# Expert loop of a mixture-of-experts trunk: gate e, up e, down e-1 on TensorE, y copied out by ScalarE, expert weights stored by the megabyte

## The chip, the cores and the metric

One core of a Trainium2 chip runs the whole program. The metric is the device time of the kernel in microseconds; lower is better. The engines are named PE (TensorE), DVE (VectorE), ACT (ScalarE), POOL (GpSimd) and SP (SyncE, which issues most DMAs here).

## What is computed

A decoder trunk of two layers over 1024 tokens of width 1024. Each layer has a mixer, then a mixture of experts, then a gated per-layer embedding. The change concerns the experts alone: each token goes to 2 of 32 experts, and an expert is a SwiGLU with a hidden width of 512, in float32.

```python
def expert_block(args):
    x_blk, e = args
    return (jax.nn.silu(x_blk @ w_gate[e]) * (x_blk @ w_up[e])) @ w_down[e]
# D_MODEL = 1024, D_EXPERT = 512, N_EXPERTS = 32, DEPTH = 2, SEQ = 1024, TOP_K = 2
```

## The kernel before, in words

Each engine runs one program written out by hand; semaphores tie them together. In each layer the tokens are normed, routed on the chip (`route_dve`, `route_pe`), and their normed rows are written to `xn_dram`. Then the class `Moe` runs one block of 128 token rows for each of the 32 experts. Tokens beyond 128 of an expert go through the `beyond_*` methods afterwards; in the profiled execution those loops do not run.

**Weights.** An expert has 6 MB: gate, up and down, each in two halves ("units") of 1 MB, 128 partitions x 2048 floats. SP (`load`, L1302) puts each unit into one of six ring slots, as soon as DVE has finished with the unit six before (`unit_dve`). To multiply in float32 with fp32r operands, each unit is split: ACT makes `hi` (L1354, a rounding copy), DVE makes `lo` = unit - hi (L1357). `hi` and `lo` have four slots (`SPLIT`), so ACT's split of a unit waits until PE has used the unit four before (`s_use`). `unit` (L1282) numbers the units in the order of use, `w_src` (L1293) gives their place in memory, `steps` (L1321) SP's order.

**Products.** A product of one unit is 12 matmuls of 128 x 512 (`product`, L1373; lines L1391 to L1393: hi*hi, lo*hi, hi*lo), so gate, up and down have 24 each. The input x of an expert is gathered by POOL (L1520) into one of two buffers, transposed by PE into PSUM banks 0 and 1 (L1370, 8 transposes), and split into `xh` by ACT (L1441) and `xl` by DVE (L1484). The hidden product `hm` = SiLU(gate) * up is made by DVE (L1491) from ACT's SiLU (`sg`, L1452) and PSUM bank 3; PE transposes it into bank 4 (L1414, 4 transposes), ACT makes `hh` (L1455), DVE `hl` (L1498). Down writes banks 5 and 6; ACT copies out the first 512 columns of y (L1467), DVE the other 512 (L1511); POOL scatters y to `y_dram` (L1525) after both, and issues the gather for a later expert behind that scatter.

**Order.** `over_loop` (L1334) runs the steps 0 and 1, then 28 more as a loop of two steps per turn, then 30, 31 and 32. Each engine's step e, in program order:

- PE: gate e; transposes of hm of e-1; transposes of x of e+1; down e-1; up e.
- ACT: d0, d1 (hi of down e-1, halves 0 and 1), u0, SiLU e, hh of e-1, xh of e+1, u1, g0 and g1 of e+1, y of e-1.
- DVE: hm of e-1, lo of d0, d1, u0, then hl of e-1, xl of e+1, lo of u1, g0, g1, y of e-1.
- SP: loads of gate e, down e-1, up e.

The last expert's y goes out by scatter, and then the combination of the experts (L1651, L1658) and the next stage begin. The memory layout before is the model's own: a unit of gate or up is 8 KB out of each 16 KB row of a partition (L1297), the same for down (L1295).

Of the kernel before, what the change touches and what calls it, by code (L numbers as in the profile page):

```python
# [30 lines left out]
P = 128  # L31
# [68 lines left out]
def program(nc, A, out):  # L100
    with ExitStack() as ctx:
# [917 lines left out]
        class Moe:  # L1019
# [4 lines left out]
            def __init__(self, l, ready):  # L1024
# [62 lines left out]
                self.s_ya, self.s_yd = S("y_act", E), S("y_dve", E)  # L1087
# [194 lines left out]
            def unit(self, e, what, half):  # L1282
# [8 lines left out]
                return 4 + 6 * (e - 1) + {"g": 0, "d": 2, "u": 4}[what] + half  # L1291

            def w_src(self, e, what, half):  # L1293
                if what == "d":
                    w = A["w_down"][self.l].rearrange("e (p q) n -> e p (q n)", q=F // P)  # L1295
                else:
                    w = A["w_gate" if what == "g" else "w_up"][self.l].rearrange("e (p k) n -> e p (k n)", k=KD)  # L1297
                if isinstance(e, int):
                    return w[e, :, half * UNIT:(half + 1) * UNIT]
                return w[bass.ds(e, 1), :, half * UNIT:(half + 1) * UNIT].rearrange("a p c -> (a p) c")  # L1300
# [20 lines left out]
            def steps(self, e):  # L1321
# [5 lines left out]
                return [(e, "g"), (e - 1, "d"), (e, "u")]  # L1327
# [69 lines left out]
            def pe(self, pe):  # L1397
# [6 lines left out]
                def step(e, r):  # L1404
# [11 lines left out]
                    if r + 1 < E:  # L1416
                        self.x_transpose(pe, e + 1, r + 1)
                    if r >= 1:
                        pe.wait_ge(*self.s_hl(e))
                        if not isinstance(e, int) or e >= 2:  # L1420
                            pe.wait_ge(*self.s_ya(e - 1))
                            pe.wait_ge(*self.s_yd(e - 1))
                        for half in range(2):
                            self.product(pe, bank(5, 2), hs, e - 1, r - 1, "d", half, half == 0, half == 1)
                    if r < E:
                        for half in range(2):
                            self.product(pe, bank(3), xs(r), e, r, "u", half, half == 0, half == 1)
# [8 lines left out]
            def act(self, act):  # L1436
# [6 lines left out]
                def step(e, r):  # L1443
                    if r >= 1:
                        for half in range(2):
                            self.split(act, e - 1, r - 1, "d", half)
                    if r < E:
                        self.split(act, e, r, "u", 0)
# [9 lines left out]
                    if r < E:  # L1458
                        self.split(act, e, r, "u", 1)
                        if r + 1 < E:  # L1460
                            for half in range(2):
                                self.split(act, e + 1, r + 1, "g", half)
                    if r >= 1:
# [3 lines left out]
                        act.activation(self.y[:, (r - 1) % 2, 0:512], bank(5), ACT.Copy).then_inc(self.s_ya.sem, 1)  # L1467
# [4 lines left out]
                x_hi(0, 0)  # L1472
                self.over_loop(act, step)
# [774 lines left out]
```

## Time and profile before

| | |
|---|---|
| median of 3 runs | 2741.37 us (2740.85 to 2744.39) |
| profiled execution, span | 2743.1 us |
| PE busy (matmul) | 2416.0 us, 88% |
| DVE busy | 1656.9 us, 60% |
| ACT busy | 1292.2 us, 47% |
| POOL busy | 248.5 us, 9% |
| DMA queue of SP | 473.64 MB, 47.3% of 16 engines |
| HBM read | 511.36 MB |
| expert stage of layer 0 | about 745 to 1378 us |
| expert stage of layer 1 | about 1938 to 2573 us |

How to read it: the shares are over the whole span, in which the expert stages are 46%; inside them all engines are busier than the shares say. Matmuls are pipelined: one of 128 x 512 is shown as 0.39 us long, but the next begins 0.227 us after it, so starts, not durations, tell what a row of matmuls takes. "Idle before" names how long an engine stood still ahead of a group of instructions, and what ended that. The granted clock is TensorE's: 1.00 stands for 2.4 GHz, 0.50 for 1.2 GHz.

### The profile page before, as it was taken

To read this page: it belongs to the slowest core of one execution; us is meant where nothing else is said; L and a number is where in the kernel's file an instruction comes from. 1 tells how busy PE (TensorE), PEld (TensorE's weight loads), DVE (VectorE), ACT (ScalarE), POOL (GpSimd) and SP (SyncE) were. 2 spreads that over 40 slices of the span, in tenths; PEclk is the share of its full clock that TensorE was granted. 3 is DMA by queue.
4 is the path that set the end of the run, shared out by engine and by line. 5 is a ranking of instruction groups with operands and counts; after the bars stand their busy time and mean duration, and the time that the engine had idled before them with its cause. 6 is when DMAs were issued, how large, how long until landed. Compare 5 with 4: busy or idle time off the path is not lost.

```text
span 2743.1 us, 28991 instructions
## 1 busy us (share of the span) xinstructions
PE 2416.0 (88%) x10524; PEld 1806.3 (66%) x10524; DVE 1656.9 (60%) x1470; ACT 1292.2 (47%) x1275; POOL 248.5 (9%) x183
## 2 busy tenths in 40 slices
PE   7999899989499999999859899796799999999778
PEld 3344466677277777777728687684577777777456
DVE  4042255533588888888754424425788888888464
ACT  2100133332177777777542333311577777777342
POOL 0000000000011111111010000000111111111110
PEclk9999999989799999999979899898899999999889
DMA  3100001000489999999651232104699999999411
GB/s 140 46 23 11 3 7 77 1 0 32 184 328 349 357 348 359 355 354 353 230 217 39 77 108 75 43 1 161 243 351 350 355 353 349 353 346 352 187 67 69
DMA packets 92963, 524.92 MB, mean 191 GB/s; under 512 B 18369, under 2 KB 19649, under 8 KB 39393
## 3 DMA queue, kind: packets, MB, share of 16 engines
q1 hardware_dynamic: 70112, 473.64, 47.3%
q0 software_dynamic: 22784, 50.37, 4.9%
q8 instruction: 45, 0.74, 0.1%
q14 instruction: 22, 0.17, 0.0%
HBM read 511.36 MB, written 46.14 MB: 203 GB/s over the span
## 4 chain that ended last, share of the span: by engine, by line
PE 68%; DVE 21%; issue 6%; DMA 3%; ACT 2%; DVEq 0%; SPq 0%; POOLq 0%; ACTq 0%; POOL 0%
DVE m__lo L1357 12%; PE banks L1391 9%; PE banks L588 9%; PE banks L1393 9%; PE banks L1392 9%; PE banks L1863 7%; PE banks L431 5%; PE banks L432 4%; PE banks L433 4%; PE banks L563 3%; PE banks L823 2%; PE banks L858 2%; DVE m__hl L1498 2%; DMA p_rows<-y_dram 1%; PE banks L843 1%
## 5 line engine op out<-in xcount | busy, mean ns | idle before, releaser
L1357 DVE TENSOR_TENSOR m__lo<-ring,m__hi 128x2048 fp32r<-128x2048 f32 x384 | 867.9, 2289 | 131.0 <-ACT m__hi L1354 131.0
L1354 ACT ACTIVATE m__hi<-ring 128x2048 fp32r<-128x2048 f32 x384 | 735.5, 1918 | 284.4 <-PE banks L1393 257.1
L1391 PE MATMUL banks<-m__hi,m__xh 128*128 128x512 f32 x1024 | 402.4, 393 | 9.7 <-DVE m__lo L1357 4.9
L1393 PE MATMUL banks<-m__hi,m__xl 128*128 128x512 f32 x1024 | 401.2, 392 | 0.0
L1392 PE MATMUL banks<-m__lo,m__xh 128*128 128x512 f32 x1024 | 401.2, 392 | 0.0
L1391 PE MATMUL banks<-m__hi,m__hh 128*128 128x512 f32 x512 | 209.3, 409 | 94.9 <-DVE m__hl L1498 94.9
L588 PE MATMUL banks<-mix_xt,ring 128*128 128x512 f32 (+1 forms) x576 | 248.7, 593 | 1.6 <-ACT mix_xt L293 0.8
L1391 PEld LDWEIGHTS banks<-m__hi,m__xh 128*128 128x128 f32 x1024 | 193.9, 189 | 51.8 <-DVE m__lo L1357 5.8
L1393 PEld LDWEIGHTS banks<-m__hi,m__xl 128*128 128x128 f32 x1024 | 193.9, 189 | 40.8
L1392 PEld LDWEIGHTS banks<-m__lo,m__xh 128*128 128x128 f32 x1024 | 194.2, 190 | 40.2
L1392 PE MATMUL banks<-m__lo,m__hh 128*128 128x512 f32 x512 | 202.4, 395 | 0.0
L1393 PE MATMUL banks<-m__hi,m__hl 128*128 128x512 f32 x512 | 202.3, 395 | 0.0
L588 PEld LDWEIGHTS banks<-mix_xt,ring 128*128 128x128 f32 (+1 forms) x576 | 106.4, 186 | 143.1 <-issue 142.1
L1391 PEld LDWEIGHTS banks<-m__hi,m__hh 128*128 128x128 f32 x512 | 97.7, 191 | 125.5 <-DVE m__lo L1357 88.2
L1525 POOL DMA_INDIRECT y_dram<-m__y,idx_y x64 | 64.8, 1012 | 1041.5 <-DVE m__y L1511 1007.7
L1520 POOL DMA_INDIRECT m__xg<-xn_dram,idx_x x64 | 140.5, 2196 | 150.7 <-DVE idx_x L1279 100.5
L431 PE MATMUL banks<-p_hi,p_xh 128*128 128x512 f32 x256 | 104.8, 409 | 31.4 <-DVE ring_lo L400 31.4
L649 DVE TENSOR_TENSOR mix_yt<-banks,mix_yt 128x512 f32<-128x512 f32 x8 | 5.2, 687 | 202.4 <-ACT mix_yt L626 202.4
L431 PE MATMUL banks<-out_hi,out_xh 128*128 128x512 f32 x256 | 104.1, 407 | 14.0 <-DVE out_xl L410 14.0
L1393 PEld LDWEIGHTS banks<-m__hi,m__hl 128*128 128x128 f32 x512 | 97.8, 191 | 21.3
L1392 PEld LDWEIGHTS banks<-m__lo,m__hh 128*128 128x128 f32 x512 | 98.0, 191 | 18.7
L886 ACT ACTIVATE mix_yt<-banks,mix_lrow 128x128 f32<-128x128 f32 (+3 forms) x64 | 47.4, 741 | 130.7 <-DVE mix_lrow L912 130.7
(284 smaller groups left out, 3602.5 us busy)
## 6 DMA issues: line engine op xcount, KB each, us to landing
ring<-w_gate SPq DMA_DIRECT2D x128, 1024.0 KB, 7.3
ring<-w_up SPq DMA_DIRECT2D x128, 1024.0 KB, 7.9
ring<-w_down SPq DMA_DIRECT2D x128, 1024.0 KB, 8.4
p_rows<-y_dram POOLq DMA_DIRECT2D x16, 1024.0 KB, 9.7
ring<-w_in_o SPq DMA_DIRECT2D x16, 1024.0 KB, 5.1
xn_dram<-m_r_xn SPq DMA_DIRECT2D x16, 512.0 KB, 2.6
ring<-w_ple_gate SPq DMA_DIRECT2D x8, 1024.0 KB, 10.9
ring<-w_in_e SPq DMA_DIRECT2D x10, 768.0 KB, 5.9
```

The costliest lines, as they stand in the source:

```text
L431: pe.matmul(bank(4 + c), x_hi, w_hi, start=(k == 0), stop=False)
L432: pe.matmul(bank(4 + c), x_hi, w_lo, start=False, stop=False)
L433: ins = pe.matmul(bank(4 + c), x_lo, w_hi, start=False, stop=(k == KD - 1))
L563: ins = pe.matmul(dst[0:w, :], wh[:, b, first + k * step:first + k * step + w], rank[:, k, hf * 512:(hf + 1) * 512], start=(k == 0), stop= ...
L588: ins = pe.matmul(bank(g % 8)[po:po + m, :], lhs, xt0[:, k, hf * 512:(hf + 1) * 512], start=(k == 0), stop=(k == KD - 1))
L1354: eng.activation(self.hi[:, slot, :], src, ACT.Copy).then_inc(self.s_hi.sem, 1)
L1357: eng.tensor_tensor(self.lo[:, slot, :], src, self.hi[:, slot, :].bitcast(F32), ALU.subtract)\
L1391: pe.matmul(o, xhk, wh_, start=st, stop=False)
L1392: pe.matmul(o, xhk, wl_, start=False, stop=False)
L1393: ins = pe.matmul(o, xlk, wh_, start=False, stop=en)
L1520: return pool.indirect_dma_start(rows, None, xn_dram, bass.IndirectOffsetOnAxis(ap=idx, axis=0), bounds_check=T - 1, oob_is_err=False)
L1863: ins = pe.matmul(bank(self.SETS[panel] + j), stay, move, start=(k == 0 and m == 0), stop=(k == KD - 1 and m == 2))
```

## The change

Four things are changed, all in `Moe` and in the host's layout of the weights:

1. PE's order in a step becomes gate e, transposes of hm and x, **up e, down e-1**; SP's loads and the numbering of the units follow it.
2. The splits and small operations move on ACT and DVE: u0 and u1 of expert e+1 are split in step e behind g0 and g1 of e+1 (u1 behind y on ACT), d0 first and d1 behind xh and xl, and `hm` of e is made in step e, behind g0 of e+1, with a new wait on the hidden transposes (`s_htr`).
3. y is copied out of PSUM by ACT in one instruction of 1024 columns; `s_yd` is gone, and DVE's copy with it.
4. `_expert_units` stores each unit of 1 MB in one piece, 128 rows of 8 KB. The loads past the 32 blocks (`beyond_sp`) become two of 1 MB where there was one of 2 MB.

```diff
@@ -1084,7 +1084,7 @@
                 self.s_hi, self.s_use = S("w_hi", 6 * E), S("w_used", 6 * E)
                 self.s_sg, self.s_hm = S("silu", E), S("hidden", E)
                 self.s_htr, self.s_hh, self.s_hl = S("h_transposed", E), S("h_hi", E), S("h_lo", E)
-                self.s_ya, self.s_yd = S("y_act", E), S("y_dve", E)
+                self.s_ya = S("y_act", E)
 
                 self.s_of, self.s_ow, self.s_oi, self.s_ox, self.s_op, self.s_oa, self.s_od, self.s_oy = (
                     Count(sem(f"beyond{l}_{n}"), 0)
@@ -1288,16 +1288,13 @@
                         return 4 + 6 * (E - 1) + half
                 if isinstance(e, int) and e == 0:
                     return {"g": 0, "u": 2}[what] + half
-                return 4 + 6 * (e - 1) + {"g": 0, "d": 2, "u": 4}[what] + half
+                return 4 + 6 * (e - 1) + {"g": 0, "u": 2, "d": 4}[what] + half
 
             def w_src(self, e, what, half):
-                if what == "d":
-                    w = A["w_down"][self.l].rearrange("e (p q) n -> e p (q n)", q=F // P)
-                else:
-                    w = A["w_gate" if what == "g" else "w_up"][self.l].rearrange("e (p k) n -> e p (k n)", k=KD)
+                w = A[{"g": "w_gate", "u": "w_up", "d": "w_down"}[what]][self.l, half]
                 if isinstance(e, int):
-                    return w[e, :, half * UNIT:(half + 1) * UNIT]
-                return w[bass.ds(e, 1), :, half * UNIT:(half + 1) * UNIT].rearrange("a p c -> (a p) c")
+                    return w[e]
+                return w[bass.ds(e, 1)].rearrange("a p n -> (a p) n")
 
             def load(self, sp, e, r, what, half):
                 u, ur = self.unit(e, what, half), self.unit(r, what, half)
@@ -1324,7 +1321,7 @@
                     return [(e, "g"), (e, "u")]
                 if isinstance(e, int) and e == E:
                     return [(e - 1, "d")]
-                return [(e, "g"), (e - 1, "d"), (e, "u")]
+                return [(e, "g"), (e, "u"), (e - 1, "d")]
 
             def sp(self, sp):
                 self.over_loop(sp, lambda e, r: [self.load(sp, x, rx, w, hf)
@@ -1415,16 +1412,15 @@
                         ins.then_inc(self.s_htr.sem, 1)
                     if r + 1 < E:
                         self.x_transpose(pe, e + 1, r + 1)
+                    if r < E:
+                        for half in range(2):
+                            self.product(pe, bank(3), xs(r), e, r, "u", half, half == 0, half == 1)
                     if r >= 1:
                         pe.wait_ge(*self.s_hl(e))
                         if not isinstance(e, int) or e >= 2:
                             pe.wait_ge(*self.s_ya(e - 1))
-                            pe.wait_ge(*self.s_yd(e - 1))
                         for half in range(2):
                             self.product(pe, bank(5, 2), hs, e - 1, r - 1, "d", half, half == 0, half == 1)
-                    if r < E:
-                        for half in range(2):
-                            self.product(pe, bank(3), xs(r), e, r, "u", half, half == 0, half == 1)
 
                 self.x_transpose(pe, 0, 0)
                 self.over_loop(pe, step)
@@ -1442,10 +1438,8 @@
 
                 def step(e, r):
                     if r >= 1:
-                        for half in range(2):
-                            self.split(act, e - 1, r - 1, "d", half)
+                        self.split(act, e - 1, r - 1, "d", 0)
                     if r < E:
-                        self.split(act, e, r, "u", 0)
                         act.wait_ge(*self.s_use(self.used(e, "g")))
                         if not isinstance(e, int) or e >= 1:
                             act.wait_ge(*self.s_hm(e))
@@ -1455,21 +1449,26 @@
                         act.activation(self.hh[:], bank(4), ACT.Copy).then_inc(self.s_hh.sem, 1)
                     if r + 1 < E:
                         x_hi(e + 1, r + 1)
-                    if r < E:
-                        self.split(act, e, r, "u", 1)
-                        if r + 1 < E:
-                            for half in range(2):
-                                self.split(act, e + 1, r + 1, "g", half)
+                    if r >= 1:
+                        self.split(act, e - 1, r - 1, "d", 1)
+                    if r + 1 < E:
+                        for half in range(2):
+                            self.split(act, e + 1, r + 1, "g", half)
+                        self.split(act, e + 1, r + 1, "u", 0)
                     if r >= 1:
                         act.wait_ge(*self.s_use(self.used(e - 1, "d")))
                         if not isinstance(e, int) or e >= 3:
                             act.wait_ge(*self.s_yst[(r - 1) % 2](self.stored(e - 3, r - 3)))
-                        act.activation(self.y[:, (r - 1) % 2, 0:512], bank(5), ACT.Copy).then_inc(self.s_ya.sem, 1)
+                        act.activation(self.y[:, (r - 1) % 2, :], bank(5, 2), ACT.Copy).then_inc(self.s_ya.sem, 1)
+                    if r + 1 < E:
+                        self.split(act, e + 1, r + 1, "u", 1)
 
                 act.wait_ge(*self.s_tab(1))
                 for half in range(2):
                     self.split(act, 0, 0, "g", half)
                 x_hi(0, 0)
+                for half in range(2):
+                    self.split(act, 0, 0, "u", half)
                 self.over_loop(act, step)
 
             def stored(self, e, r):
@@ -1486,33 +1485,32 @@
 
                 def step(e, r):
                     if r >= 1:
-                        dve.wait_ge(*self.s_use(self.used(e - 1, "u")))
-                        dve.wait_ge(*self.s_sg(e))
-                        dve.tensor_tensor(self.hm[:], self.sg[:], bank(3), ALU.mult).then_inc(self.s_hm.sem, 1)
-                        for half in range(2):
-                            self.split(dve, e - 1, r - 1, "d", half)
-                    if r < E:
-                        self.split(dve, e, r, "u", 0)
-                    if r >= 1:
+                        self.split(dve, e - 1, r - 1, "d", 0)
                         dve.wait_ge(*self.s_hh(e))
                         dve.tensor_tensor(self.hl[:], bank(4), self.hh[:].bitcast(F32),
                                           ALU.subtract).then_inc(self.s_hl.sem, 1)
                     if r + 1 < E:
                         x_lo(e + 1, r + 1)
+                    if r >= 1:
+                        self.split(dve, e - 1, r - 1, "d", 1)
+                    if r + 1 < E:
+                        self.split(dve, e + 1, r + 1, "g", 0)
                     if r < E:
-                        self.split(dve, e, r, "u", 1)
-                        if r + 1 < E:
-                            for half in range(2):
-                                self.split(dve, e + 1, r + 1, "g", half)
-                    if r >= 1:
-                        dve.wait_ge(*self.s_use(self.used(e - 1, "d")))
-                        if not isinstance(e, int) or e >= 3:
-                            dve.wait_ge(*self.s_yst[(r - 1) % 2](self.stored(e - 3, r - 3)))
-                        dve.tensor_copy(self.y[:, (r - 1) % 2, 512:1024], bank(6)).then_inc(self.s_yd.sem, 1)
+                        dve.wait_ge(*self.s_use(self.used(e, "u")))
+                        dve.wait_ge(*self.s_sg(e + 1))
+                        if not isinstance(e, int) or e >= 1:
+                            dve.wait_ge(*self.s_htr(e))
+                        dve.tensor_tensor(self.hm[:], self.sg[:], bank(3), ALU.mult).then_inc(self.s_hm.sem, 1)
+                    if r + 1 < E:
+                        self.split(dve, e + 1, r + 1, "g", 1)
+                        for half in range(2):
+                            self.split(dve, e + 1, r + 1, "u", half)
 
                 for half in range(2):
                     self.split(dve, 0, 0, "g", half)
                 x_lo(0, 0)
+                for half in range(2):
+                    self.split(dve, 0, 0, "u", half)
                 self.over_loop(dve, step)
 
             def gather(self, pool, idx, rows):
@@ -1531,7 +1529,6 @@
 
                 def store(e):
                     pool.wait_ge(*self.s_ya(e + 1))
-                    pool.wait_ge(*self.s_yd(e + 1))
                     self.scatter(pool, idx_y[:, e:e + 1], self.y[:, e % 2, :]).then_inc(self.s_yst[e % 2].sem, 16)
 
                 pool.wait_ge(*self.s_xg(1))
@@ -1562,10 +1559,11 @@
                     with sp.Fori(0, n) as j:
                         sp.wait_ge(*self.s_of(j + 1))
                         e = sp.value_load(ov_e[0:1, bass.ds(j, 1)], min_val=0, max_val=E - 1)
-                        for m, (w, q) in enumerate((("w_gate", KD), ("w_up", KD), ("w_down", F // P))):
-                            src = A[w][self.l].rearrange("e (p q) n -> e p (q n)", q=q)[bass.ds(e, 1)]
-                            sp.dma_start(ring[:, 2 * m:2 * m + 2, :].rearrange("p a c -> p (a c)"),
-                                         src.rearrange("a p c -> (a p) c")).then_inc(self.s_ow.sem, 16)
+                        for m, w in enumerate(("w_gate", "w_up", "w_down")):
+                            for half in range(2):
+                                src = A[w][self.l, half][bass.ds(e, 1)]
+                                sp.dma_start(ring[:, 2 * m + half, :],
+                                             src.rearrange("a p n -> (a p) n")).then_inc(self.s_ow.sem, 16)
                 sp.wait_ge(*self.s_odone(1))
 
             def beyond_pool(self, pool):
@@ -1595,7 +1593,6 @@
             def beyond_pe(self, pe):
                 n = self.number(pe)
                 pe.wait_ge(*self.s_ya(E))
-                pe.wait_ge(*self.s_yd(E))
                 with pe.If(n > 0):
                     with pe.Fori(0, n) as j:
                         pe.wait_ge(*self.s_ox(16 * j + 16))
@@ -1603,7 +1600,7 @@
                             ins = pe.transpose(bank(0, 2)[:, k * P:(k + 1) * P], self.xg[:, 0, k::KD], ident[:])
                         ins.then_inc(self.s_op.sem, 1)
                         pe.wait_ge(*self.s_oa(4 * j + 1))
-                        pe.wait_ge(*self.s_ow(48 * j + 48))
+                        pe.wait_ge(*self.s_ow(96 * j + 96))
                         for m in range(2):
                             for k in range(KD):
                                 w = ring[:, 2 * m + k // 4, (k % 4) * 512:(k % 4 + 1) * 512]
@@ -2199,6 +2196,12 @@
     return np.ascontiguousarray(w.reshape(k, P, -1, width).transpose(2, 1, 0, 3).reshape(-1, P, k * width))
 
 
+def _expert_units(w):
+
+    l, e, k, n = w.shape
+    return np.ascontiguousarray(w.reshape(l, e, P, 2, k // (2 * P) * n).transpose(0, 3, 1, 2, 4))
+
+
 def _layout(x, p, positions, norm_mix, norm_ffn, w_in_e, conv_w, q_norm, w_q_up, kv_norm, w_kv_up, w_out_e,
             w_in_o, v_norm, w_s, b_s, w_out_o, w_router_group, w_router_expert, w_gate, w_up, w_down,
             norm_ple, w_ple_gate, w_ple_proj, final_norm):
@@ -2226,7 +2229,7 @@
         "w_out_e": _panels(w_out_e[0], 512), "w_in_o": _panels(w_in_o[0], 512), "w_out_o": _panels(w_out_o[0], 512),
         "w_s_t": w_s[0].transpose(2, 0, 1), "b_s": b_s[0].reshape(1, SGG * P),
         "w_router": router.reshape(DEPTH, KD, P, NG + E).transpose(0, 2, 1, 3),
-        "w_gate": w_gate, "w_up": w_up, "w_down": w_down,
+        "w_gate": _expert_units(w_gate), "w_up": _expert_units(w_up), "w_down": _expert_units(w_down),
         "w_ple_gate": np.stack([_panels(w, 512) for w in w_ple_gate]),
         "w_ple_proj": np.stack([_panels(w, 512) for w in w_ple_proj]),
         "p_t": p[:, 0].reshape(DEPTH, T, 2, P).transpose(0, 3, 2, 1),
```

## Rows read from the trace of the kernel before

**Rows 1.** The page's costliest groups: busy, mean ns, idle before and what ended it.

```profile
L1391 PE MATMUL banks<-m__hi,m__hh 128*128 128x512 f32 x512 | 209.3, 409 | 94.9 <-DVE m__hl L1498 94.9
```

**Rows 2.** Windows of one step: PE, PEld, DVE, ACT, POOL busy, PEclk, DMA share, GB/s.

```profile
1056.00:1075.32 19.32, 17.98 (x86) 14.97 (x85) 16.56 (x11) 14.00 (x10) 3.29 (x3) 1.00 0.98 358
2231.41:2250.74 19.33, 17.99 (x86) 14.96 (x85) 16.55 (x11) 13.99 (x11) 3.29 (x3) 1.00 0.98 366
2250.74:2270.26 19.52, 17.98 (x86) 14.97 (x85) 16.57 (x11) 14.00 (x11) 1.86 (x2) 1.00 0.94 332
```

**Rows 3.** Chain of waits from 1056 to 1095: start us, us, what.

```profile
1056.56 3.80 DVE m__lo L1357 x2
...
1060.96 0.69 DVE m__hl L1498
1061.66 0.12 issue
...
1075.88 3.80 DVE m__lo L1357 x2
```

**Rows 4.** Timeline of the same step, PE and ACT: start us, us, engine, line.

```profile
1058.91 0.63 PE L1414 MATMUL banks<-ident,m__hm 128*128 128x128 f32 x4
1059.19 0.60 ACT L1452 ACTIVATE m__sg<-banks 128x512 f32<-128x512 f32 x1 [0.88 <-PE banks L1393]
...
1059.38 1.06 PE L1370 MATMUL banks<-ident,m__xg 128*128 128x128 f32 x8
...
1061.78 0.49 PE L1391 MATMUL banks<-m__hi,m__hh 128*128 128x512 f32 x1 [1.34 <-DVE m__hl L1498]
...
1067.34 0.39 PE L1391 MATMUL banks<-m__hi,m__xh 128*128 128x512 f32 x1
...
1072.78 0.39 PE L1391 MATMUL banks<-m__hi,m__xh 128*128 128x512 f32 x1
```

**Rows 5.** Groups by form from 1056 to 1095: count, busy us, mean ns, idle before.

```profile
L1357 DVE TENSOR_TENSOR m__lo<-ring,m__hi 128x2048 fp32r<-128x2048 f32 x13 | 29.4, 2288 | 4.2 <-ACT m__hi L1354 4.2
L1354 ACT ACTIVATE m__hi<-ring 128x2048 fp32r<-128x2048 f32 x12 | 23.0, 1919 | 8.3 <-PE banks L1393 8.3
...
L1484 DVE TENSOR_TENSOR m__xl<-banks,m__xh 128x1024 fp32r<-128x1024 f32 x2 | 2.5, 1225 | 0.0
...
L1441 ACT ACTIVATE m__xh<-banks 128x1024 fp32r<-128x1024 f32 x2 | 2.0, 1024 | 0.6 <-PE banks L1370 0.6
...
L1511 DVE COPY m__y<-banks 128x512 f32<-128x512 f32 x2 | 1.4, 684 | 0.0
...
L1467 ACT ACTIVATE m__y<-banks 128x512 f32<-128x512 f32 x2 | 1.1, 574 | 0.0
```

**Rows 6.** DMA view from 1056 to 1095; issues end with median us to landing.

```profile
DMA packets 2317, 13.85 MB, mean 355 GB/s; under 512 B 484, under 2 KB 484, under 8 KB 768
...
ring<-w_down SPq DMA_DIRECT2D x4, 1024.0 KB, 8.7
...
m__xg<-xn_dram,idx_x POOLq DMA_INDIRECT x3, 11.0
```

**Rows 7.** Window of the first six expert loads of layer 0, columns as in 2.

```profile
696.00:707.00 11.00, 10.68 (x30) 2.94 (x29) 0.00 (x0) 1.35 (x3) 0.00 (x0) 1.00 1.02 429
```

**Rows 8.** Chain of the whole span, its longest pieces: first and last of 28 steps' splits.

```profile
1978.80 3.80 DVE m__lo L1357 x2
...
2503.34 3.80 DVE m__lo L1357 x2
```

**Rows 9.** Chain at the start and the tail of layer 0: start us, us, what.

```profile
755.26 1.92 ACT m__hi L1354
...
771.92 0.50 PE banks L1391
...
1343.42 0.69 DVE m__hm L1491
...
1369.96 0.79 PE banks L1391
```

## Prediction

> **What bounds the kernel now.** I read the page's costliest groups first. Nearly all matmuls of the expert stages belong to three lines, and only one of their groups has idle time worth the name ahead of it: the first matmul of the down projection waits 94.9 us in all for DVE's `hl` [rows 1]. Next the busy times of single expert steps (one step is one turn of PE's program: gate of e, down of e-1, up of e). A step takes 19.32 us; PE is busy 17.98 of them, DVE 16.56, ACT 14.00, at a granted clock of 1.00 (2.4 GHz), and the DMA share is 0.94 to 0.98 [rows 2]. So three resources are above 0.85, and the question is which wait ends last. The chain of waits inside one step answers it: two splits on DVE (3.80 us), then `hl` (0.69 us), 0.12 us of hand-over, then PE's matmuls, and 19.32 us after the first split the same again [rows 3]. The timeline of the same step shows the hole: hidden transposes at 1058.91, x transposes from 1059.38 to 1060.44, then nothing until the down projection at 1061.78, 1.34 us later [rows 4]. PE waits because `hl` stands on DVE's queue behind three splits of 2.29 us each (d0, d1, u0) [rows 5]. PE and DVE hold each other: the hidden product `hm` can start only when up has ended, the splits come behind it, `hl` behind them, and down behind that.
>
> **Change 1, the order on PE: gate e, up e, down e-1.** Nothing is added; 24 matmuls of up now stand between the transposes and down. From the starts of gate, down and up the three groups take 5.45 (1053.46, that is 1072.78 less a step, to 1058.91), 5.56 and 5.44 us, and the transposes 0.47 and 1.06 [rows 4]. Their sum is 17.98 us; the 0.12 us by which down is longer than the other two is its first matmul after the hole (0.49 instead of 0.39 us). The floor of PE is thus 17.86 to 17.98; I take **17.92 us** for a step. Whether PE gets there depends on every queue, so I wrote one step out with t = 0 at gate's first matmul, durations from [rows 4, 5] (`hh` taken like SiLU, 0.60; hl 0.69 from [rows 3]), and 0.3 us from the slot of PE's last matmul to its reader (SiLU starts 0.28 us after 1058.91 [rows 4]).
> PE: gate 0 to 5.45, hidden transposes to 5.9, x transposes to 7.0, up to 12.4, down to 17.9.
> ACT: d0 hi 3.2 to 5.1; SiLU 5.75 to 6.35; `hh` to 6.95; x_hi 7.3 to 8.3; d1 hi to 10.2; g0 hi of the next expert to 12.1 (its slot is free at 10.0); g1 hi waits for up's last matmul, 12.7 to 14.6; u0 hi waits for half of down, 15.4 to 17.4; y waits for all of down, 18.2 to 19.3; u1 hi to 21.1, which is where d0 of the next step goes on (21.1 less 17.9 is 3.2).
> DVE: d0 lo 5.6 to 7.9, `hl` to 8.6, x_lo to 9.8, d1 lo 10.3 to 12.6, g0 lo to 14.9, `hm` of this expert to 15.6, g1 lo to 17.9, u0 lo to 20.2, u1 lo 21.2 to 23.5.
> Against PE's needs: `hl` 8.6 for 12.4, d0 7.9 for 12.4, d1 12.6 for 15.1, x_lo 9.8 for 17.9, g0 14.9 for 17.9, g1 17.9 for 20.6, u0 20.2 for 24.9, `hm` 15.6 for the next hidden transposes at 23.4. The smallest margin is 2.5 us (d1). So the 1.34 us stall goes and PE itself is next.
>
> **Change 2, the splits moved on ACT and DVE.** No split is added or removed: six of 1.92 us on ACT and six of 2.29 us on DVE per step [rows 5]. DVE has a new wait in front of `hm` (up done, SiLU done, hidden transposes done); behind it are queued g1, u0 and u1 lo, which keep the margins above. ACT's u1 hi now stands behind y, hence behind the end of down; its lo is there at 23.5 and wanted at 27.6.
>
> **Change 3, y by ACT alone.** DVE loses 0.68 us per step; ACT's copy grows from 0.57 us to about that of x_hi, the same 1024 columns from PSUM, 1.02 us [rows 5]. Nobody on PE waits for y before the next down, 11 us later. POOL's scatter and the gather queued behind it go out 19.3 us into the step: the gather (11.0 us to landing [rows 6]) is wanted 20 us after that. Cost nothing; at the tail, where the scatter is on the chain, about 0.35 us.
>
> **Change 4, loads.** SP issues the same six loads per step in another order, each when DVE has written the lo of the unit six before. In the schedule a ring slot is held by its splits for 4.7 to 5.2 us, so a load has at least 17.9 - 5.2 = 12.7 us; now it takes 8.7 us to land in the slowest of the three groups [rows 6]. The rate must rise: 13.85 MB in 39 us are 6.86 MB per step [rows 6], 355 GB/s now and 383 at 17.92 us. The share of 0.98 looks like a full queue, but the first six expert units, with the layout of before and no gather or scatter beside them, came at 429 GB/s at a share of 1.02 [rows 7]: the engines can do more than the steps ask, and every wait of ACT's hi ends with PE, none with a load [rows 5]. For the new layout no row of before exists. Its price lies between a gain of nothing (loads are hidden) and the DMA rivals below; rows stay 8 KB each, as I read the diff, and so I take zero.
> Here a rule of the Trainium skill speaks against the change. DMA: Bandwidth & Descriptors, section "Where 436 GB/s comes from", says that between HBM and SBUF the HBM side binds at about 358 GB/s for a core, and the steps run at 332 to 366. By it a step could not fall below about 19.2 us, an estimate from that page. The 429 GB/s of the six loads disagree with it for a core that runs alone.
>
> **Ends of a layer.** *Start:* now u1's hi of expert 0 stands behind SiLU and x_hi and begins at 755.26; PE reaches the first down at 771.92 [rows 9], so gate of expert 2 starts near 782.9 (two groups of 5.5 on). With both u splits ahead of the loop, up 0 runs 754.4 to 759.9, gate 1 follows with its second half waiting for a split until 763.3 and ends at 766.0, transposes 767.5, up 1 773.0, down 0 778.4: 4.5 us earlier. *Tail:* gate 31 starts at about 1343.1 (0.3 before `hm` at 1343.42); the last down starts at 1369.96 [rows 9], 26.9 us on. In the new order gate, up 31 and down 30 end at 16.9; ACT then does y (to 18.2), d0 hi (20.1) and `hh` (20.7), DVE d0 lo (22.5) and `hl` (23.2), so down 31 starts at 23.3. That is 3.6 us earlier, less 0.35 for the longer y: 3.2. Both ends run partly at 1.2 GHz after an idle PE (0.79 us for a first matmul [rows 9]); I leave that as it is.
>
> **Sum.** Between gate 2 and gate 31 lie 29 steps. Layer 0: 29 x (19.32 - 17.92) = 40.6, with the ends 4.5 + 3.2: 48.3 us. Layer 1: 27 steps from 1978.80 to 2503.34 are 19.43 us each [rows 8], because every second step has 0.19 us more [rows 2]; I keep that as 0.10 per step, so 29 x (19.43 - 18.02) = 40.9, plus 7.7: 48.6 us. Together 96.9 us. The profiled execution is 2743.1 us, 1.7 above the median of 2741.4: 2743.1 - 96.9 = 2646.2, less 1.7: **2644 us**.
>
> **Rivals.**
> *DVE takes PE's place.* DVE idles 2.76 us per step now, all of it in waits on ACT and PE. If these stay, its step is 15.88 + 2.76 = 18.64 us. For: 0.88 busy at the new pace. Against: the written-out margins. Price: 29 x 0.68 + 29 x 0.79 = 42.6, plus 15.4 for the ends: 58 us, 2683 us.
> *The DMA queues are full.* For: the share of 0.98 at 358 and 366 GB/s [rows 2]. At these two rates a step is 6.86 MB / 358 = 19.16 us or 18.74. The gain is 29 x (0.16 + 0.27) + 15.4 = 28 us or 29 x (0.58 + 0.69) + 15.4 = 52 us: 2689 to 2713 us. Against: 429 GB/s [rows 7]. The rule that would give this is the one of the Trainium skill named above.
> *It does not do what it says:* up finds its halves late as down found `hl`, and the 1.34 us come back in front of up or gate. 2736 to 2747 us. Against: u0's lo is 4.7 us early.
> *Slower.* One mechanism: reading each MB from one compact piece of HBM lowers the rate of the loads. It decides once a step needs more than 19.64 us (19.37, the mean of both layers, plus 15.4 us of ends over 58 steps), that is below 349 GB/s. At the lowest rate of a step, 332 GB/s [rows 2], a step is 20.66 us: 29 x (1.34 + 1.23) - 15.4 = 59 us more, 2800 us. Nothing in the profile speaks for it but that the layout is untried.
>
> **Chances.** Forecast 0.70, DVE 0.10, DMA full 0.08, no change 0.04, slower 0.08. The forecast's own range is 2632 (17.86 us per step, no extra in layer 1, better ends) to 2660 (18.1 to 18.2 us per step). To hold 8 in 10 the range goes to the first rival and to the better end of the second: 2632 to 2690. Faster by over 0.2% (5.5 us, about what a measurement of this kernel can tell from no change): 0.88; within: 0.04; slower: 0.08.
>
> **What would show it.** In the profile after: steps of about 17.9 us with PE busy all of them; no wait of PE on `hl` except at the two tails; the chain in a step made of PE lines alone; DVE busy 15.9 and ACT 14.4 per step; expert loads landing in under 12.7 us and a rate near 383 GB/s. The forecast is wrong if ACT's hi waits for a load, if DVE's lo stands ahead of PE's matmuls in the chain, if PE's granted clock leaves 1.00 inside the stages, or if a step keeps a hole ahead of up.

## The result and the profile after

The changed kernel takes 2631.27 us (median of 4 runs, 2629.96 to 2631.97) against 2742.88 us of the kernel before (median of 4, 2740.85 to 2745.14): a ratio of 0.9594 with a 95% interval of 0.9583 to 0.9606, 111.6 us less. The forecast was 2644 us, 96.9 us less, with a range from 2632 to 2690. The time lies 0.7 us below that range: the direction held, and so did the wait named as the bound, though its cause only in part; the size did not, and the gain is 15% larger than forecast.

From the page after: the engine shares, then the first matmuls (hi*hi) of gate and up (`m__xh`) and of down (`m__hh`), with their busy time, mean ns and idle time before:

```profile
PE 2391.7 (91%) x10524; PEld 1794.9 (68%) x10524; DVE 1605.4 (61%) x1406; ACT 1305.9 (50%) x1275; POOL 283.3 (11%) x183
...
L1388 PE MATMUL banks<-m__hi,m__xh 128*128 128x512 f32 x1024 | 407.9, 398 | 5.0 <-DVE m__xl L1483 4.7
...
L1388 PE MATMUL banks<-m__hi,m__hh 128*128 128x512 f32 x512 | 201.4, 393 | 10.7 <-DVE m__hl L1490 10.7
```

PE's wait on `hl`, 94.9 us in [rows 1], is 10.7 us, and the two tails are all of it. One step of layer 0 and a longer stretch of layer 1, with the columns of [rows 2]:

```profile
1000.00:1017.75 17.75, 17.75 (x85) 14.90 (x85) 15.76 (x10) 14.19 (x10) 3.91 (x2) 1.00 0.98 396
2300.00:2350.00 50.00, 50.00 (x239) 42.00 (x239) 44.02 (x26) 40.24 (x29) 11.74 (x6) 1.00 0.99 383
```

A step is 17.747 us in both layers, PE is busy all of it, and in these two windows the loads run at 383 and 396 GB/s (6.86 MB per step of 17.747 us are 387 on average). Of the chain of waits inside that step only PE's lines are left, where [rows 3] had DVE's splits and `hl`; the line says what share of the chain each source line has:

```profile
by line: PE banks L1388 31.7%; PE banks L1389 31.5%; PE banks L1390 30.3%; PE banks L1367 5.0%; PE banks L1411 2.6%
```

The timeline of the same step, first instruction of each part of PE's program (compare [rows 4]):

```profile
1005.94 0.39 PE L1388 MATMUL banks<-m__hi,m__xh 128*128 128x512 f32 x1
...
1011.39 0.63 PE L1411 MATMUL banks<-ident,m__hm 128*128 128x128 f32 x4
...
1011.85 1.06 PE L1367 MATMUL banks<-ident,m__xg 128*128 128x128 f32 x8
...
1012.67 0.48 PE L1388 MATMUL banks<-m__hi,m__xh 128*128 128x512 f32 x1
...
1018.25 0.39 PE L1388 MATMUL banks<-m__hi,m__hh 128*128 128x512 f32 x1
```

Gate takes 5.45 us, the hidden transposes 0.46, the x transposes 0.82 (1011.85 to 1012.67, though their line says 1.06), up 5.58 with its slower first matmul, down 5.44. The sum is 17.75.

**Where the 114.9 us between the two profiled executions (2743.1 and 2628.2 us) are.** Gate 2 to gate 31 (29 steps): 560.3 to 514.7 us in layer 0 and 563.1 to 514.7 in layer 1, 94.0 us together. From the first x transposes to gate 2: 42.3 to 37.3 and 41.4 to 36.4, 9.9 us. From gate 31 to the issue of the last scatter: 36.5 to 32.8 and 35.3 to 32.4, 6.5 us. The remaining 4.4 us lie outside the expert loops, where nothing was changed. Single runs of the kernel before spread over 2736 to 2748 us, and the two medians are 111.6 us apart, 1.2 us more than the 110.4 us of these three stretches, so I take the 4.4 us for spread.

### The profile page after: what moved, and what is told of

Its sections match the earlier page's. It is cut to its first block, busy times and chain, and to the rows that moved or that the text cites. A ratio compares the mean times of both kernels' runs of the same rounds, so it can differ in the third digit from the quotient of the medians.

```text
span 2628.2 us, 28835 instructions
## 1 busy us (share of the span) xinstructions
PE 2391.7 (91%) x10524; PEld 1794.9 (68%) x10524; DVE 1605.4 (61%) x1406; ACT 1305.9 (50%) x1275; POOL 283.3 (11%) x183
## 4 chain that ended last, share of the span: by engine, by line
PE 86%; DVE 7%; DMA 3%; ACT 2%; issue 1%; SPq 0%; DVEq 0%; POOLq 0%; ACTq 0%; POOL 0%
PE banks L1388 13%; PE banks L1390 13%; PE banks L1389 13%; PE banks L588 9%; PE banks L1860 7%; PE banks L431 5%; PE banks L432 5%; PE banks L433 5%; PE banks L563 3%; PE banks L823 2%; PE banks L1367 2%; PE banks L858 2%; DMA p_rows<-y_dram 1%; PE banks L843 1%; PE banks L1411 1%
## 5 line engine op out<-in xcount | busy, mean ns | idle before, releaser
L1351 ACT ACTIVATE m__hi<-ring 128x2048 fp32r<-128x2048 f32 x384 | 721.2, 1911 | 122.2 <-PE banks L1390 94.8
L1388 PE MATMUL banks<-m__hi,m__xh 128*128 128x512 f32 x1024 | 407.9, 398 | 5.0 <-DVE m__xl L1483 4.7
L1388 PE MATMUL banks<-m__hi,m__hh 128*128 128x512 f32 x512 | 201.4, 393 | 10.7 <-DVE m__hl L1490 10.7
L1518 POOL DMA_INDIRECT m__xg<-xn_dram,idx_x x64 | 174.1, 2720 | 150.1 <-DVE idx_x L1279 100.5
```

Of the source, the lines that this page charges most:

```text
L1351: eng.activation(self.hi[:, slot, :], src, ACT.Copy).then_inc(self.s_hi.sem, 1)
L1388: pe.matmul(o, xhk, wh_, start=st, stop=False)
L1518: return pool.indirect_dma_start(rows, None, xn_dram, bass.IndirectOffsetOnAxis(ap=idx, axis=0), bounds_check=T - 1, oob_is_err=False)
```

## The experiments

**Is it the layout?** Once undone in the changed kernel, once alone in the kernel before. The edit, and its reverse:

```diff
-                w = A[{"g": "w_gate", "u": "w_up", "d": "w_down"}[what]][self.l, half]
+                if what == "d":
+                    w = A["w_down"][self.l].rearrange("e (p q) n -> e p (q n)", q=F // P)
+                else:
+                    w = A["w_gate" if what == "g" else "w_up"][self.l].rearrange("e (p k) n -> e p (k n)", k=KD)
...
-        "w_gate": _expert_units(w_gate), "w_up": _expert_units(w_up), "w_down": _expert_units(w_down),
+        "w_gate": w_gate, "w_up": w_up, "w_down": w_down,
```

> The changed kernel with one part undone: the expert weights keep the layout of before (8 KB out of each 16 KB row). Theory O (the gain is the order on PE, the layout gives nothing): steps of 17.74 us, median within 3 us of 2631. Theory L (the compact megabyte helps the loads, and part of the extra gain over the forecast is from it): loads land later and the time is 5 to 15 us above 2631. Read also: landing times of the three groups of loads (7.2, 8.3, 7.5 us in the changed kernel) and the GB/s of a step (385).

> The kernel before with the new layout of the expert weights alone. Theory O: no change, 2741 to 2744 us, steps of 19.32 us, PE's wait on hl stays at 95 us. Theory L: some of it faster, by 5 us or more. The slower rival of the prediction (one compact piece of HBM is read at a lower rate): landing times above 7.3, 7.9 and 8.4 us, no change in time while loads are hidden.

Measured: 2633.32 us for the first (2630.70 to 2634.45), steps of 17.74 and 17.75 us. For the second a ratio of 1.0006 to the kernel before (interval 0.9996 to 1.0016), 2743.28 us, steps of 19.32 us. Loads of the first, in two steps from 1000 us on, with their median time to landing:

```profile
ring<-w_down SPq DMA_DIRECT2D x4, 1024.0 KB, 7.7
ring<-w_gate SPq DMA_DIRECT2D x4, 1024.0 KB, 7.2
ring<-w_up SPq DMA_DIRECT2D x4, 1024.0 KB, 8.6
```

The changed kernel has 7.8, 6.9 and 8.3 us in the same stretch. In the second run the loads of gate, up and down land after 7.0, 7.7 and 8.5 us over the whole execution, against 7.3, 7.9 and 8.4 in the kernel before. With the loads hidden the layout gives nothing and costs nothing; theory L and the slower rival fall. Whether it matters where the loads are the bound was not run.

**Is it the order on PE, or the new queues on ACT and DVE?** The kernel before with nothing but the order (and what must follow it in the numbering, SP's loads and the names of the splits):

```diff
-                return 4 + 6 * (e - 1) + {"g": 0, "d": 2, "u": 4}[what] + half
+                return 4 + 6 * (e - 1) + {"g": 0, "u": 2, "d": 4}[what] + half
...
                         self.x_transpose(pe, e + 1, r + 1)
+                    if r < E:
+                        for half in range(2):
+                            self.product(pe, bank(3), xs(r), e, r, "u", half, half == 0, half == 1)
                     if r >= 1:
                         pe.wait_ge(*self.s_hl(e))
```

> The kernel before with the order gate, up, down on PE and in SP's loads, and the queues of ACT and DVE left as they were but for the names (ACT: u0, u1, d0, SiLU, hh, xh, d1, g0, g1, y; DVE: hm, u0, u1, d0, hl, xl, d1, g0, g1, y), y still shared, layout of before. Theory O1 (the order on PE is all that is needed): steps of 17.74 us, about 2632 us. Theory O2 (without the new queues DVE becomes the bound, since its y waits for the end of down and holds up hm and the splits): steps of 18.1 to 18.8 us, 2655 to 2695 us, and DVE's lo in the chain of waits.

Measured: 2633.11 us (2631.17 to 2636.17), a ratio of 0.9602 (0.9581 to 0.9623), steps of 17.75 us. One step of it:

```profile
1000.00:1017.75 17.75, 17.75 (x86) 14.89 (x85) 16.31 (x11) 13.42 (x11) 3.75 (x2) 1.00 1.00 390
```

PE is busy throughout, with DVE at 16.31 us. The order alone takes off 109 us where the whole change took off 112, and the intervals of the two ratios overlap; the rearranged queues and the whole y on ACT are not needed for it. Theory O2 falls.

**Was the stall DVE's queue, as the prediction said?** The kernel before, with one block moved:

```diff
                             self.split(dve, e - 1, r - 1, "d", half)
-                    if r < E:
-                        self.split(dve, e, r, "u", 0)
                     if r >= 1:
                         dve.wait_ge(*self.s_hh(e))
                         dve.tensor_tensor(self.hl[:], bank(4), self.hh[:].bitcast(F32),
                                           ALU.subtract).then_inc(self.s_hl.sem, 1)
+                    if r < E:
+                        self.split(dve, e, r, "u", 0)
```

> The kernel before with one line moved: on DVE hl stands ahead of u0's lo instead of behind it; PE's order is that of before. Tells what part of the stall of 1.34 us (1.58 us with the part of the transposes that was counted as work) is DVE's queue and what part is the chain transposes, hh, hl itself. Theory Q (the queue, as the prediction put it): the whole stall goes, steps near 17.8 us, some 85 us faster. Theory C (the chain itself is most of it): hh ends 60.27, hl can end at 61.0 at the earliest instead of 61.65, so 0.6 to 0.7 us per step, 18.65 us, 35 to 42 us faster.

Measured: 2700.64 us (2700.45 to 2701.27), 41.2 us less than before; steps of 18.67 us in layer 0. Its timeline around the hole:

```profile
1013.06 1.06 PE L1370 MATMUL banks<-ident,m__xg 128*128 128x128 f32 x8
...
1013.36 0.59 ACT L1455 ACTIVATE m__hh<-banks 128x512 fp32r<-128x512 f32 x1
...
1013.99 0.69 DVE L1496 TENSOR_TENSOR m__hl<-banks,m__hh 128x512 fp32r<-128x512 f32 x1 [1.46 <-ACT m__hh L1455]
...
1014.81 0.49 PE L1391 MATMUL banks<-m__hi,m__hh 128*128 128x512 f32 x1 [0.69 <-DVE m__hl L1496]
```

Now DVE waits 1.46 us for `hh`, so no queue is ahead of `hl`, and PE still stands. The x transposes free PE 0.82 us after 1013.06, at 1013.88; down starts at 1014.81. Of the stall of 1.58 us (1060.20 to 1061.78 in [rows 4], with the transposes at 0.82), 0.65 us were the queue and 0.93 us the chain transposes, `hh`, `hl` itself. Theory C holds. ACT's SiLU ends just ahead of `hh` and might be taken for a second queue. But the hidden transposes start at 1012.59 and are shown 0.63 us long, and ACT's `xh` starts 0.12 us after the shown end of its own transposes (1014.24 after 1014.12), so `hh` could not have started much before 1013.34: SiLU costs it some 0.02 us, by this estimate. With DVE idle ahead of `hl`, another order on DVE has nothing left to gain there; matmuls put between the transposes and down cover what remains.

**Does y on ACT alone matter?** In the changed kernel y was shared again (ACT columns 0 to 511, DVE the others between its two u splits).

```diff
-                        act.activation(self.y[:, (r - 1) % 2, :], bank(5, 2), ACT.Copy).then_inc(self.s_ya.sem, 1)
+                        act.activation(self.y[:, (r - 1) % 2, 0:512], bank(5), ACT.Copy).then_inc(self.s_ya.sem, 1)
...
+                        dve.tensor_copy(self.y[:, (r - 1) % 2, 512:1024], bank(6)).then_inc(self.s_yd.sem, 1)
```

> The changed kernel with y shared between ACT and DVE again (512 columns each). Theory O: nothing in the steps, since both queues have room (DVE 15.9 + 0.7 of 17.74 us): 2630 to 2632 us, perhaps 0.4 us less at each of the two tails. Rival D (DVE is nearly the bound, its 0.68 us count): up to 0.68 us per step, 2640 to 2670 us.

Measured: 2632.11 us (2630.32 to 2633.53), steps of 17.75 us. No difference in the steps or in the time. The tails, from gate 31 to the issue of the last scatter, are 0.4 and 0.5 us shorter (32.85 to 32.41 and 32.45 to 31.93), as expected, and less than the spread of the runs.

**What do transposes cost PE?** The term that I suspected:

```diff
-                for k in range(KD):
+                for k in 2 * list(range(KD)):
                     ins = pe.transpose(bank(0, 2)[:, k * P:(k + 1) * P], self.xg[:, b, k::KD], ident[:])
```

> The changed kernel with the eight transposes of x made twice in every step (same result). Measures the term that the forecast seems to have mis-sized. If eight transposes cost PE their shown span of 1.06 us, as the forecast counted: steps of 18.80 us. If they cost eight starts (0.11 to 0.12 us apart): steps of 18.6 to 18.65 us. If they cost the 0.82 us found between their first start and the next matmul's: 18.56 us. Whole kernel 55 to 68 us above 2631.

Measured: 2689.87 us (2 runs), steps of 18.647 us, 0.90 us more than 17.747. Its timeline:

```profile
1007.79 1.96 PE L1367 MATMUL banks<-ident,m__xg 128*128 128x128 f32 x16
1009.50 0.48 PE L1388 MATMUL banks<-m__hi,m__xh 128*128 128x512 f32 x1
```

Sixteen transposes are shown 1.96 us long, and the next matmul starts 1.71 us after the first of them. Eight more cost eight starts, 0.11 us each. The shown length overstates the cost to PE by 0.24 us for eight and 0.25 us for sixteen: once per row of transposes, however long the row.

**How much room has DVE?** A seventh subtraction of a unit per step, into a tile that nothing reads:

```diff
                     eng.wait_ge(*self.s_hi(u + 1))
+                    if again:
+                        eng.tensor_tensor(self.more[:], src, self.hi[:, slot, :].bitcast(F32), ALU.subtract)
```

> The changed kernel with one instruction of 2.29 us more on DVE per step (a seventh subtraction of 128 x 2048 into a tile that nothing reads, behind hm). Tests the margins of the written-out step. By them: DVE is busy 15.9 + 2.3 = 18.2 us per step and becomes the bound: steps of 18.2 to 18.6 us, 2655 to 2680 us, DVE's lo in the chain. If DVE's real room were much smaller than its idle time (waits that stay), steps of 19.5 us or more (DVE's idle time of 1.9 us per step kept on top): 2735 us.

Measured: 2632.79 us (2 runs), steps of 17.75 us. Both numbers that I had expected were wrong. Its DVE:

```profile
1006.04 0.75 DVE L1506 TENSOR_TENSOR m__hm<-m__sg,banks 128x512 f32<-128x512 f32 x1
1006.64 2.35 DVE L1356 TENSOR_TENSOR m__more<-ring,m__hi 128x2048 f32<-128x2048 f32 x1
1008.84 8.96 DVE L1357 TENSOR_TENSOR m__lo<-ring,m__hi 128x2048 fp32r<-128x2048 f32 x4
1017.65 0.75 DVE L1493 TENSOR_TENSOR m__hl<-banks,m__hh 128x512 fp32r<-128x512 f32 x1
1018.25 1.28 DVE L1486 TENSOR_TENSOR m__xl<-banks,m__xh 128x1024 fp32r<-128x1024 f32 x1
1019.38 4.55 DVE L1357 TENSOR_TENSOR m__lo<-ring,m__hi 128x2048 fp32r<-128x2048 f32 x2
```

Consecutive subtractions start 2.20 us apart (1006.64 to 1008.84, and four from there to 1017.65), not 2.29, and the small ones 0.60 and 1.13. Seven times 2.20, twice 0.60 and 1.13 are 17.73 us: DVE is full and just keeps PE's pace. So the changed kernel has some 2.2 us of room on DVE per step, all of the 1.99 us that it is shown idle and a little more, and the rival that had DVE take PE's place is ruled out.

**How near are the loads to their limit?** More to load per step, into a tile that nothing reads:

```diff
+                def more(e, r):
+                    if not isinstance(e, int) or e >= 2:
+                        sp.wait_ge(*self.s_more((e - 1) * 16))
+                    sp.dma_start(self.more[:], self.w_src(e, "g", 0)[:, 0:1024]).then_inc(self.s_more.sem, 16)
```

> The changed kernel with 0.5 MB more to load per step (a half of a gate unit again, into a tile that nothing reads), so 7.38 MB per 17.74 us = 416 GB/s are asked. Theory B (the six loads of the stage's start show the bound, 429 GB/s, less what gather and scatter cost): steps stay at 17.74 us or grow to 18.2 us at most. Theory H (the HBM side binds near 358 to 385 GB/s): steps of 7.38/385 to 7.38/358 = 19.2 to 20.6 us, 90 to 180 us more than 2631.

> The same with 1 MB more per step, 7.91 MB, 446 GB/s asked at the old pace: more than any row showed. Every theory has the loads as the bound now; the step tells the rate. Theory B: 7.91 MB at 400 to 425 GB/s = 18.6 to 19.8 us per step, 2685 to 2760 us, ACT's hi waits for loads. Theory H: 7.91 MB at 358 to 385 = 20.5 to 22.1 us, 2800 to 2890 us.

Measured: 2672.63 us (2 runs) and 2740.66 us (8 runs). With 0.5 MB more, nine steps of layer 0 and eight of layer 1 keep 17.75 us, and the rest take 18.82 us; with 1 MB more they take 19.83. That is 7.38 MB / 18.82 us = 392 GB/s and 7.91 / 19.83 = 399 GB/s. Two stretches of the first, one at full pace and one after it (columns of [rows 2]), then two of its waits (who waited for whom: us, times, longest) and its loads from 1200 to 1250 us:

```profile
781.00:799.00 18.00, 18.00 (x88) 15.15 (x87) 16.00 (x10) 14.26 (x11) 4.08 (x3) 1.00 1.02 420
...
1100.00:1150.00 50.00, 48.49 (x223) 38.72 (x222) 42.60 (x24) 36.63 (x25) 9.54 (x6) 1.00 1.01 394
```

```profile
ACT m__hi L1363 <- DMA ring<-w_gate: 7.1, 5, 1.8
ACT m__hi L1363 <- DMA ring<-w_down: 4.7, 3, 1.6
```

```profile
ring<-w_up SPq DMA_DIRECT2D x6, 1024.0 KB, 14.4
ring<-w_gate SPq DMA_DIRECT2D x5, 1024.0 KB, 14.3
ring<-w_down SPq DMA_DIRECT2D x5, 1024.0 KB, 14.3
```

This is what full queues look like here: loads land after 14 us instead of 7 to 8, and ACT waits for them. With 0.5 MB more, theory B's bound of 18.2 us for a step was too low, and theory H's 19.2 us too high; with 1 MB more, the step is at the upper end of B's 18.6 to 19.8 us and below H's 20.5 to 22.1. What the loads hold on average is 392 to 399 GB/s and not the 429 of six loads alone [rows 7]. It is no fixed ceiling: in the steps at full pace the same mix, gather and scatter included, ran at up to 420 GB/s (the first line above) and the loads from 775 to 800 us landed after 8.3 to 9.3 us. Why the rate falls once ACT waits for loads stays open. The changed kernel asks for 387 on average, so it has little room left, 1 to 3%.

**Layer 1's extra 0.19 us in every second step.** The kernel before with three transposes more on PE ahead of each loop:

```diff
-                for k in range(KD):
+                for k in ([0, 1, 2] if r == 0 else []) + list(range(KD)):
```

> The kernel before with three transposes more on PE ahead of each layer's expert loop, nothing in the loop: it moves the place of the loop's instructions. Asks where the 0.19 us more in every second step of layer 1 come from, which the forecast kept and which are gone in the changed kernel. If from where PE's instructions lie: the pattern changes in layer 1 or appears in layer 0 (each 3 us in all). If from the data of layer 1 or its gathers: the same pattern, 19.32 and 19.52 in turn in layer 1 alone.

Measured: 2742.95 us, a ratio of 1.0000 (0.9988 to 1.0011), and the same pattern: 19.32 in layer 0, 19.32 and 19.52 in turn in layer 1. Moving the loop by three transposes doesn't change it. The pattern is also there with `hl` moved up (18.67 and 18.88), and gone in every kernel in which up covers the wait. Its cause stays open.

**The tail.** The chain at the tail of layer 0 in the changed kernel (start us, us, what):

```profile
1307.86 1.91 ACT m__hi L1351
...
1309.79 2.29 DVE m__lo L1354
1312.08 0.61 DVE m__hl L1490
...
1312.74 0.80 PE banks L1388
```

`hh` and `hl` stand behind a split that could have been made long before. The edit, on ACT (and the same on DVE behind the last `hm`):

```diff
                         self.split(act, e + 1, r + 1, "u", 0)
+                    if r == E - 1:
+                        for half in range(2):
+                            self.split(act, e, r, "d", half)
                     if r >= 1:
                         act.wait_ge(*self.s_use(self.used(e - 1, "d")))
```

> The changed kernel with one thing more: at the end of a layer both splits of the last down stand ahead of y of expert 30 on ACT, and behind the last hm on DVE, instead of behind y and around hl. In the changed kernel PE stands still 5.4 us between the last hidden transposes (1306.74) and the last down (1312.74), and the chain there is y, hi, lo, hl. Theory T (that queue is the tail): hidden transposes end 1307.2, y ends 1308.0, hh 1308.6, hl 1309.3, down starts near 1309.4, 3.3 us earlier in each layer, and some matmuls more at 2.4 GHz if the shorter idle time keeps the clock: 6 to 11 us less than 2631 in all. Rival: the scatter and the reload of rows behind it do not move with it, no change.

Measured: 2620.93 us (5 runs, 2619.95 to 2621.92), a ratio of 0.9556 to the kernel before (0.9543 to 0.9569), and 10.3 us less than the changed kernel, whose runs all lie above. The chain is now y, `hh`, `hl`, down:

```profile
1309.12 0.49 ACT m__y L1465
1309.61 0.43 issue
1310.04 0.60 ACT m__hh L1449
...
1310.66 0.70 DVE m__hl L1494
...
1311.40 0.50 PE banks L1388
```

Down follows the hidden transposes (1308.92) after 2.5 us instead of 6.0 (1306.74 to 1312.74), and its first matmul takes 0.50 us instead of 0.80. PE had stood still for 1.86 us ahead of it, in the changed kernel for 5.37 us. The windows behind it, of this version and of the changed kernel (columns of [rows 2]), show the granted clock:

```profile
1311.00:1315.00 4.00, 3.60 (x16) 2.94 (x17) 0.35 (x1) 0.00 (x0) 0.88 (x1) 1.00 0.13 47
```

```profile
1312.74:1316.00 3.26, 3.26 (x8) 2.58 (x9) 2.14 (x1) 0.00 (x0) 0.00 (x0) 0.50 0.01 3
```

It is 1.00 (2.4 GHz) in the first and 0.50 (1.2 GHz) in the second. The 24 matmuls of that down take 5.79 us (1311.40 to 1317.19) instead of 8.17 (1312.74 to 1320.91). In layer 1 down starts as much earlier, and after the same wait of 1.86 us, but there the clock fell for a time from the fifth matmul on:

```profile
2442.00:2446.00 4.00, 3.88 (x11) 3.07 (x12) 0.06 (x1) 0.00 (x0) 0.59 (x1) 0.66 0.14 51
```

So the tail is 5.9 us shorter in layer 0 (32.85 to 26.95) and 3.9 in layer 1 (32.45 to 28.55): 7.0 us by the earlier start, the rest by the clock. Why it held in one layer and not in the other stays open. Theory T holds, and this version beats both kernels.

## Why the prediction was wrong, point by point

- **What bounds the kernel: the wait right, its cause right in part.** The wait on `hl` went and took its time with it. "PE waits because `hl` stands on DVE's queue behind three splits" holds for 0.65 us of 1.58; the other 0.93 us are the chain through ACT and DVE, as the run with `hl` moved up shows. The forecast gained the whole wait all the same, since its order on PE covers both parts.
- **The step of PE: the term that failed.** The prediction counted "the transposes 0.47 and 1.06" and made of it a floor of 17.86 to 17.98 us. The 0.47 goes from start to start, the 1.06 is the shown length of a pipelined row. From start to start it is 0.82, a quarter of a microsecond less. The slower first matmul, of which the prediction took off half, stayed: up has 5.58 us. So 17.747 us instead of 17.92, and 0.173 x 58 steps = 10.0 us. The doubled transposes show the size: 0.90 for eight more, not 1.06.
- **Layer 1's extra:** "I keep that as 0.10 per step" was wrong by 29 x 0.10 = 2.9 us; it went with the stall, for a reason that stays open. These two terms are about 13 of the 14.7 us that were missing (96.9 forecast, 111.6 measured), and the ends of the layers are 1 us more. The two terms also put the lower end at 2632, since 17.86 was its floor.
- **The ends of a layer: right in size.** 4.5 us forecast at the start, 4.98 and 4.96 found; 3.2 at the tail, 3.7 and 2.8.
- **Queues of ACT and DVE: right.** `hl` was written out as ending 8.6 us into the step and ends at 8.2 (1014.17 less 1005.94); no wait of PE on a split is left in the steps. The priced DVE rival let DVE's idle time stay on top of its busy time; it did not stay (1.99 us of a step are left of 2.76), and 2.2 us more work fitted into it. Its 15.88 us were shown lengths taken for cost, as in the floor. And the new queues were not needed.
- **y by ACT alone and the layout: nothing in the steps, as forecast.**
- **Loads: the verdict right, the room wrong.** The prediction took 429 GB/s as what the engines can do. Over many steps they hold 392 to 399 in this mix, with up to 420 for some steps, against 387 asked. The rule of the Trainium skill that was weighed there (DMA: Bandwidth & Descriptors, "Where 436 GB/s comes from", about 358 GB/s between HBM and SBUF) does not bind this core running alone, since whole steps ran at 396. But a limit between the two would have had a place among the rivals.
- **Chances.** None of the rivals came true. What was missing was a case on the fast side: the range had bounds for every cost that could grow and took the floor of PE for certain.

## What to carry to other kernels

When an engine waits for a short chain through two others, first look for work of its own that can go between the two ends of the chain; that gained 109 us here, while clearing the queue in the chain gained 41. Take the cost of pipelined instructions from starts, to the start of whatever comes next, for every engine and also for short rows; shown lengths overstate it. A high DMA share alone does not tell a full queue; the time from issue to landing and waits for loads do. And look at the last turn of a loop by itself: splits that are in the right place in the steps stood in front of the critical chain there.

## What the runs showed of the hardware that I had not expected

- The share of the DMA engines is 0.94 to 0.98 at 332 to 366 GB/s [rows 2], 0.98 and 0.99 at 396 and 383 in the changed kernel, and 1.01 at 394 where the loads are the bound: it can't tell one from the other. The landing times can (7 to 8 us in the one, 14 us in the other).
- Subtractions of 128 x 2048 on DVE are shown 2.29 us long and start 2.20 us apart, and with every gap filled DVE works at that pace.
- The bound by the loads shows late: with 0.5 MB more per step, eight or nine steps went by at full pace before they grew longer; with 1 MB more it was four. In those steps the loads came at up to 420 GB/s, faster than what they held afterwards.
